# Two expert layers beside a context stream: seven equal passes in the first layer, a context softmax turned one step later

## The edit

`PASS_RANKS`, `PASSES`, `RANK_STEPS` and the tables made from them become one per layer. Layer 0 gets seven passes of four experts, by rank 0 to 27, and the loop serves ranks 28 to 31 and whatever overflows 32 places. Layer 1 keeps its eight passes. `RANKED` becomes 28 for both layers, so the table of ranked experts is longer. `MOE_PLAN` is written anew: layer 0 takes 70 context steps (63 before), layer 1 takes 53 (59 before). In a "head" step VectorE now normalises head i-2, TensorE transposes head i-3 and makes O at odd steps, `cz` has a fourth buffer (in `cq`, whose first heads are read by then), and the list has one more step, 141.

```
-PASS_RANKS = ((4, 5, 6, 7), (0,), (8, 9, 10, 11), (1,), (12, 13, 14, 15), (2, 3), (16, 17, 18, 19), (20, 21, 22, 23))
-RANKED = 24
-PASSES = len(PASS_RANKS)
+PASS_RANKS = (
+    tuple(tuple(range(4 * i, 4 * i + 4)) for i in range(7)),
+    ((4, 5, 6, 7), (0,), (8, 9, 10, 11), (1,), (12, 13, 14, 15), (2, 3), (16, 17, 18, 19), (20, 21, 22, 23)))
+RANKED = max(sum(map(len, v)) for v in PASS_RANKS)
+PASSES = tuple(len(v) for v in PASS_RANKS)
...
-RANK_STEPS = (1, 2, 3, 4, 8, 12, 16, RANKED)
+RANK_STEPS = ((4, 8, 12, 16, 20, 24, 26, 28), (1, 2, 3, 4, 8, 12, 16, 24))
...
-MOE_PLAN = (("111111111", "100111010", "111211111", "100111010", "111211111", "100111010", "212211112", "212100000"),
-            ("111111111", "100101010", "111111111", "100101010", "111111111", "100101010", "112111111", "334300000"))
+MOE_PLAN = (("111212111",) * 6 + ("211000000",),
+            ("111111111", "000101010", "111111111", "000101010", "111111111", "000101010", "111111111", "332000000"))
...
-    steps += [("head", n) for n in range(HQ + 4)]
+    steps += [("head", n) for n in range(HQ + 5)]
...
-        cz = [X(0, 512), X(512, 512), W(11520, 512)]
+        cz = [X(0, 512), X(512, 512), W(11520, 512), cq[:, 0:2].rearrange("p a s -> p (a s)")]
...
-                        if i % 2 == 0 and 4 <= i < HQ + 4:
-                            pair = (i - 4) // 2
+                        if i % 2 and i >= 5:
+                            pair = (i - 5) // 2
...
-                        if 2 <= i < HQ + 2:
-                            v = i - 2
+                        if 3 <= i < HQ + 3:
+                            v = i - 3
                             pe.wait_ge(c_p, v + 1)
...
-                            if i >= 3:
-                                is_filled(act, ctile["T", i - 3])
+                            if i >= 4:
+                                is_filled(act, ctile["T", i - 4])
+                            elif i == 3:
+                                is_filled(act, t)
...
-                        if 1 <= i <= HQ:
-                            v = i - 1
+                        if 2 <= i < HQ + 2:
+                            v = i - 2
...
-                step(tt(stage, rk.unsqueeze(2).broadcast_to([P, 32, 8]), K("rstep").unsqueeze(1).broadcast_to([P, 32, 8]),
+                step(tt(stage, rk.unsqueeze(2).broadcast_to([P, 32, 8]), K("rstep")[:, 8 * l:8 * l + 8].unsqueeze(1).broadcast_to([P, 32, 8]),
                         ALU.is_lt))
```

More of the change, by code:

```diff
@@ L58, with rank_tables @@
 INFO = 1 + RANKED + MAX_BLOCKS
[L59 to L62 removed]
+RANK_STEPS = ((4, 8, 12, 16, 20, 24, 26, 28), (1, 2, 3, 4, 8, 12, 16, 24))
+def rank_tables(l):
     home, room = np.zeros(RANKED + 1), np.zeros(RANKED + 1)
[L65 removed]
+    for i, ranks in enumerate(PASS_RANKS[l]):
         for j, r in enumerate(ranks):
@@ L164, in shape_constants @@
     put("rev", N_EXPERTS - 1 - np.arange(N_EXPERTS)[None, :])
-    put("gthresh", np.where(np.arange(MAX_GROUPS) > 0, P * PASSES // BLK + GRP * np.arange(MAX_GROUPS), -1)[None, :])
-    put("rstep", np.array(RANK_STEPS)[None, :])
-    put("rcoef", rank_tables()[None, :])
+    put("gthresh", np.concatenate([np.where(np.arange(MAX_GROUPS) > 0, P * n // BLK + GRP * np.arange(MAX_GROUPS), -1)
+                                   for n in PASSES])[None, :])
+    put("rstep", np.concatenate(RANK_STEPS)[None, :])
+    put("rcoef", np.concatenate([rank_tables(l) for l in range(2)])[None, :])
     put("halfcol", np.stack([p < 64, p >= 64], 1) * 0.125)
@@ L458, in expert_jobs @@
             moe_banks.append([last_in[b] for b in X_BANKS])
-            for i, ranks in enumerate(PASS_RANKS):
+            for i, ranks in enumerate(PASS_RANKS[l]):
                 ctx_jobs(l, i, "g")
@@ L704, in left_over @@
                     for ph in range(6):
-                        sp.wait_ge(m["phase"], 6 * i + (6 * PASSES + ph - 2))
+                        sp.wait_ge(m["phase"], 6 * i + (6 * PASSES[l] + ph - 2))
                         for j in range(GRP):
@@ L719, in _ @@
                     l = behind[0]
-                    sp.wait_ge(moe[l]["phase"], more * 6 + (6 * PASSES - 2 + (n - moe_end[l]) // GRP))
+                    sp.wait_ge(moe[l]["phase"], more * 6 + (6 * PASSES[l] - 2 + (n - moe_end[l]) // GRP))
                 elif n >= RING:
@@ L1211, in left_over @@
                         return ring[:, r, :]
-                    one_pass(i + PASSES, GRP, left_over, lambda at: None)
-                pe.wait_ge(m["summed"], 4 * n + (4 * PASSES + 1))
+                    one_pass(i + PASSES[l], GRP, left_over, lambda at: None)
+                pe.wait_ge(m["summed"], 4 * n + (4 * PASSES[l] + 1))
             def rms_sums(name, n_sq):
@@ L1597, in one_pass @@
                     ctx("s")
-                for i in range(PASSES):
+                for i in range(PASSES[l]):
                     one_pass(i, lambda at: ctx(l, i, at))
@@ L1603, in experts @@
                 with act.Fori(0, n) as i:
-                    one_pass(i + PASSES, lambda at: None)
+                    one_pass(i + PASSES[l], lambda at: None)
                 layer_norm(f"ln{l}b", 2, l)
@@ L1808, in ctx @@
                             r.then_inc(c_p, 1)
-                        if i >= 5 and i % 2:
-                            pair = (i - 5) // 2
+                        if i >= 6 and i % 2 == 0:
+                            pair = (i - 6) // 2
                             copy_tile(ctile["O", pair], uc[:, pair], S)
@@ L2136, in routing @@
                 step(dve.tensor_reduce(nblk, over, AX_X, ALU.add))
-                step(dve.tensor_tensor_scan(end, nblk, zero32, float(P * PASSES // BLK), ALU.add, ALU.add))
+                step(dve.tensor_tensor_scan(end, nblk, zero32, float(P * PASSES[l] // BLK), ALU.add, ALU.add))
                 base, lower = new(32), new(32)
@@ L2175, in routing @@
                 step(ts(fl[0:1, more], fl[0:1, more], float(N_EXPERTS - 1), 1.0, ALU.min, ALU.add))
-                step(tt(tb_[0:1, 0, 0:MAX_GROUPS], end[0:1, 31:32].broadcast_to([1, MAX_GROUPS]), K("gthresh")[0:1],
+                step(tt(tb_[0:1, 0, 0:MAX_GROUPS], end[0:1, 31:32].broadcast_to([1, MAX_GROUPS]), K("gthresh")[0:1, MAX_GROUPS * l:MAX_GROUPS * l + MAX_GROUPS],
                         ALU.is_gt))
@@ L2240, in experts @@
                 with dve.Fori(0, n) as i:
-                    one_pass(i + PASSES, lambda at: None)
+                    one_pass(i + PASSES[l], lambda at: None)
                 cnt["xs"] += 1
-                dve.wait_ge(m["summed"], 4 * n + (4 * PASSES + 1))
+                dve.wait_ge(m["summed"], 4 * n + (4 * PASSES[l] + 1))
                 dve.wait_ge(xs_done, cnt["xs"])
```

28 lines of the change are left out of this document (14 added, 14 removed).

## What the kernel has to compute

```
eid = grp * 8 + top2_in_group                       # 512 choices over 32 experts
y[token] += gate * ((silu(x @ w1[e]) * (x @ w3[e])) @ w2[e])
```

## Baseline

| what | value |
|---|---|
| median of the runs | 2652.16 us |
| the profiled execution, own time | 2653.61 us |
| its span | 2651.7 us |
| TensorE busy | 2322.9 us (88%) |
| VectorE, ScalarE busy | 769.1 us (29%), 463.2 us (17%) |
| mean granted TensorE clock | 0.939 |
| bytes moved by the load queue | 664.84 MB |
| expert loads of 1 MiB | 360 |

### One profiled run, no edit

The page is one execution under the profiler, slowest core; times in us unless marked ns, Lnnn a source line. Parts: engine busy times, 40 slices in busy tenths (PEclk is TensorE's granted clock), DMA queues, the critical chain, the costliest instruction groups (busy, mean ns, idle before and its releaser), DMA issues.

```text
span 2651.7 us, 29654 instructions
## 1 busy us (share of the span) xinstructions
PE 2322.9 (88%) x11896; PEld 1614.3 (61%) x11896; DVE 769.1 (29%) x1935; ACT 463.2 (17%) x1156; POOL 27.7 (1%) x43
## 2 busy tenths in 40 slices
PE   5977988888997579898989989659999999989999
PEld 3643854445663247485656546337678888568888
DVE  1135335422111120843212123136810003671000
ACT  1021113321000021320000021022710002351000
POOL 0000000000000000000000000000000000110000
PEclk8999989999998889999999999879899999899999
DMA  9799288859799974809887989972024443303430
GB/s 398 313 390 371 89 364 333 368 193 421 296 401 412 421 308 159 349 1 390 342 350 277 415 347 395 421 320 96 11 97 159 152 152 126 109 23 127 149 121 16
DMA packets 94053, 675.05 MB, mean 255 GB/s; under 512 B 10833, under 2 KB 10993, under 8 KB 12385
## 3 DMA queue, kind: packets, MB, share of 16 engines
q1 hardware_dynamic: 91296, 664.84, 62.1%
q0 software_dynamic: 2048, 5.21, 0.7%
q10 hardware_dynamic: 576, 3.15, 0.3%
HBM read 672.11 MB, written 1.05 MB: 254 GB/s over the span
## 4 chain that ended last, share of the span: by engine, by line
PE 71%; DMA 15%; DVE 9%; ACT 2%; issue 2%; SPq 1%; DVEq 0%; ACTq 0%
PE bank L760 69%; DMA ring<-in_moe_w 13%; DMA ring<-in_w_ada 1%; DMA ring<-in_even_w_out 1%; DVE work L2330 1%; DVE tiny L2318 1%; DVE work L1855 1%; ACT work L1381 1%; DVE scratch L1855 1%; PE bank L1266 1%; DVE work L2341 1%; ACT res L1381 0%; ACT u L1381 0%; SPq L692 0%; ACT scratch L1381 0%
## 5 line engine op out<-in xcount | busy, mean ns | idle before, releaser
L760 PE MATMUL bank<-u,ring 128*128 128x256 f32 x2912 | 649.8, 385 | 35.0 <-ACT u L1381 22.5
L760 PEld LDWEIGHTS bank<-u,ring 128*128 128x128 f32 x2912 | 561.7, 193 | 122.8 <-issue 32.7
L760 PE MATMUL bank<-ring,work 128*32 128x512 f32 (+2 forms) x2880 | 467.6, 678 | 127.5 <-DMA ring<-in_moe_w 115.5
L760 PEld LDWEIGHTS bank<-ring,work 128*32 128x32 f32 (+2 forms) x2880 | 142.3, 130 | 408.0 <-issue 404.4
L1381 ACT ACTIVATE work<-bank 128x256 f32<-128x256 f32 (+2 forms) x150 | 73.6, 491 | 1097.4 <-PE bank L760 884.6
L760 PE MATMUL bank<-scratch,ring 128*128 128x256 f32 x1120 | 257.7, 386 | 3.0 <-ACT scratch L1381 3.0
L760 PEld LDWEIGHTS bank<-scratch,ring 128*128 128x128 f32 x1120 | 212.0, 193 | 55.2 <-issue 23.8
L760 PE MATMUL bank<-work 128*128 128x128 f32 (+3 forms) x1216 | 221.4, 337 | 26.5 <-DVE work L2234 11.4
L760 PEld LDWEIGHTS bank<-work 128*128 128x128 f32 (+2 forms) x1216 | 179.6, 198 | 63.1 <-issue 26.5
L760 PE MATMUL bank<-work,ring 128*128 128x256 f32 x704 | 152.4, 379 | 2.5 <-DVE work L2364 2.5
L760 PEld LDWEIGHTS bank<-work,ring 128*128 128x128 f32 x704 | 133.6, 190 | 21.4 <-issue 3.3
(11 more groups left out here) (235 smaller groups left out, 1743.7 us busy)
## 6 DMA issues: line engine op xcount, KB each, us to landing
ring<-in_moe_w SPq DMA_DIRECT2D x360, 1024.0 KB, 15.4
ring<-in_w_ada SPq DMA_DIRECT2D x96, 1024.0 KB, 11.3
ring<-in_w_gate_up SPq DMA_DIRECT2D x44, 1024.0 KB, 6.9
ring<-in_w_down SPq DMA_DIRECT2D x23, 1024.0 KB, 5.5
ring<-in_ctx_gate_up SPq DMA_DIRECT2D x22, 1024.0 KB, 16.2
ring<-in_even_w_in SPq DMA_DIRECT2D x14, 1024.0 KB, 10.8
ring<-in_odd_w_in SPq DMA_DIRECT2D x12, 1024.0 KB, 19.5
ring<-in_na_w_qkv SPq DMA_DIRECT2D x12, 1024.0 KB, 4.8
```

The source lines that it names most:

```text
L760: return pe.matmul(o, l, r, start=start, stop=stop, skip_group_check=True)
```

## On the chip

Faster: a run takes 3.4% less time than it did.

The changed kernel takes **2564.95 us** (median of 4 runs) where the kernel before took 2651.88 beside it: a ratio of **0.9663**, 95% interval 0.9643 to 0.9682. The profiled span is 2563.0 us against 2651.7, 88.7 less. The forecast was 2567, the range 2546 to 2605.

What follows compares the result with a forecast made beforehand. TensorE's matmuls mostly, then loads, were taken to bound the kernel, neither full. Layer 0 -66, routing +1, layer 1 -20 sum to -85 us: 2653.6 to 2568.6, 2567 as median; range 2546 to 2605.

Steps and rivals of the forecast that it cites:

- Layer 0, -66: Layer 0, fewer passes: -76 us if loads ran at 421 GB/s without loss, plus 10 lost in passes 1 and 3.
- the low end: Smallest gain foreseen: layer 0 wins only 39 us if passes 1 to 5 each lose 7.4; whole kernel 2611 us.
- the rival of the context chain: Layer 0: context steps bind, passes 1 to 5 each lose 7.4 us, 37 instead of 10; 2594 us, chance 0.17.
- The turn, 0: Softmax normalised a step later: no gain, because VectorE's copy of the output tile still ends TensorE's 2.39 us wait.
- Routing, +1: Ahead of the first expert load: three operations grow from 768 to 896 elements, 0.5 us per layer, +1 us.
- Layer 1, -20: Layer 1, six context steps fewer (53 for 59): -20 us, ends -31 and -3.
- The third norm: Layer 1: third context norm moves from between passes 5 and 6 to between 4 and 5; -8 there, +5 here.
- the three panels, -7.5: Layer 1: three context panels fewer to load, where the loads bind, -7.5 us.
- the clock: Rival: load waits in layer 0 slow TensorE's clock and its context steps; 2900 us, chance 0.03.
- the ceiling on loads: Rival: loads cannot exceed their mean 363 and 372 GB/s in the expert layers; 2653 us, no change, chance 0.03.
- the second loop round: Rival: layer 0's loop still runs twice because an expert has over 32 tokens; 2628 us, chance 0.02.
- That layer 1 gives nothing: Rival: each step removed from layer 1 only uncovers a wait; 2587 us, chance 0.13.

Runs made afterwards that it cites:

- ten rounds: Changed kernel with layer 0's one- and two-expert passes back, nine written passes and one loop round, and layer 1's old steps: ratio 0.9978.
- turn alone: Kernel before with only the softmax normalised a step later, a fourth row buffer and one more context step: ratio 0.9973.
- held panel: Changed kernel with one layer 1 context step moved from the end of pass 1 to the end of pass 2: ratio 0.9705.
- old steps: Changed kernel, seven passes kept, with 64 context steps in layer 0 instead of 70 and layer 1's former 59: ratio 0.9690.

## Afterwards

### Why the prediction was right, point by point

- **Layer 0, -66: measured -68.2.** The mechanism is shown by the ten rounds: the loss was TensorE's time in passes with few loads. Left is 1 - 416/421 of 538.6 us, 6.4 us instead of 10. Pass 1 was to lose 8; the one stretch at 277 GB/s loses 10 x (1 - 277/421) = 3.4, and its period was 65.5 us, not 68 (62.1 to 66.0 in other kernels with the same pass), so eleven steps of attention were priced too high. Pass 3, with the second norm, was to lose 2 and loses 0.9 (60 us at 415). The same layer 0 ended 4.2 us earlier in two other profiled executions, so how near -68.2 lies to -66 is in part luck. One sum of the working does not close: the waits and the slow phase of pass 6 in the earlier trace rows make 8.9 us, not the 7.4 that its period leaves; this touches the low end and the rival of the context chain, not the forecast.
- **The turn, 0:** inside its bounds, but mis-sized. I looked at the wait that stays and not at the one behind a gather, 3.91 us, which goes. Alone on the kernel before it gave some 7 us by the runs, 4 of them seen as waits; in the changed kernel what it gives could not be measured.
- **Routing, +1.** Its three operations with 896 elements take 1.08 us each instead of 0.95, 0.13 more where 0.16 was estimated. The stage between the layers was 2.6 us longer, but this says nothing of routing: with the old routing the turn alone had 263.6 us there, with the new one the ten rounds had 261.0. Profiled executions differ by that much.
- **Layer 1, -20: measured -22.0.** The steps behind the gather were to save 1.9 us each; passes 1 and 3 fell by 1.7. Pass 2 was to win 6 and won 7.8; the restart came 5 us after the tokens, and the held panel undoes it. The third norm was to give -8 and cost 5: passes 4 to 6 together changed by +3.8 - 1.1 - 10.2 = -7.5, better than the net -3, and its wait went along to the new place:

```profile
1437.53 8.88 PE L763 MATMUL bank<-ring,work 128*64 128x512 f32 x34 [4.65 <-ACT work L1384]
```

  That the gain is the norm's place was not tested by itself. The two plans that put it amid pass 4 had a longer pass 4 (80.4 and 75.4 us), but waits of 14.0 and 9.0 us for loads stand there ahead of the norm's 6.13. The term mis-sized in the other direction is the three panels, -7.5: the passes left over, 0, 7 and the loop, changed by -2.3, +0.9 and -1.9, -3.3 together. These two errors of some 4 us each cancelled, so the sum of layer 1 is nearer to the measurement than its terms: that is luck.
- **What was to be seen.** Right: eight conversions in layer 0, the last landing at 878.4 us, the restart in layer 1. Not right in two places: pass 2 took 59.1 and pass 6 63.3 us, under 65; and the stretch at 90 GB/s at the start of layer 1's pass 6 is not gone but weaker, 170 GB/s over the 10 us from 1480.

Of the rivals, the clock fell with the 3.72-us steps, the ceiling on loads with 416 GB/s, the second loop round with the eight conversions. That layer 1 gives nothing fell with its 22 us; that the context chain binds layer 0 fell with 415 to 422 GB/s in the windows of passes 3 to 5.

### What to carry to other kernels

Cut the work into rounds whose loads last as long as their compute: a round with a quarter of the loads but the full matmul cost stops the load queue, whatever its neighbours could use. Once a stage runs at the rate of its loads, each filler step in it is free on the compute engine and costs what it loads itself (six steps with three panels, 7.3 us here), so ask of every pass which of the two ends last before moving a step into or out of it. And where filler runs in a fixed order, moving one step moves all seams behind it: what sits at the seam was worth more here than the step: a panel held over the first phase cost 6.8 us beyond its step of 3.6, and a norm amid a pass a wait of 6.13.

### What was not expected of the hardware

The rate of 421 GB/s for one core held over hundreds of microseconds: 420 as a mean of the 525 us from 340 to 865 in the kernel with the old steps.

```profile
340.00:865.00 525.00, 435.07 (x2707) 248.09 (x2705) 137.99 (x335) 85.56 (x205) 0.00 (x0) 0.92 1.01 420
```

And a stage can look bound by TensorE by its busy share while it is bound by loads: pass 0 of layer 1 kept its length with four of its nine context steps taken out, and the waits for loads grew by 9.0 us in their place.
